# Latent attention: full 128-column tiles of plain and rotary q/k, and scores as float32r products in half-array pairs

### What does this kernel compute?

```python
q = (rmsnorm(c_q, q_norm) @ w_uq).reshape(b, s, 8, 64 + 32)
q_nope, q_pe = q[..., :64], q[..., 64:]
q = concatenate([q_nope, axial_rope(q_pe, row, col)], -1)
kv = (rmsnorm(c_kv, kv_norm) @ w_ukv).reshape(b, s, 8, 64 + 64)
k_nope, v = kv[..., :64], kv[..., 64:]
k_pe = axial_rope(k_rope[:, :, None, :], row, col)       # one key part for all heads
k = concatenate([k_nope, broadcast_to(k_pe, (b, s, 8, 32))], -1)
out = blocked_attention(q, k, v, (64 + 32) ** -0.5)      # 4 blocks of 128 queries, 512 keys
```

### What does the change do?

The host lays the weights out anew: the plain columns of all heads side by side, the rotary columns of four heads side by side, and the shared key's 32 columns four times over. A q or k tile is then 128 columns: four plain q tiles (two heads each), two rotary q tiles (four heads each), four plain k tiles, one rotary key tile. The rotary tiles are woven into the memory units, as are their three rotations, each over 128 partitions. All parts are split into high and low. The scores of two heads are made together: six float32r products for each head, over 64 rows each, the two heads on the two halves of the array and into two banks. The scores of both units of a pair now stand at the first of the two steps. The copies by GpSimd are gone.

```diff
@@ plan
-    for step in ("q0", "q1", "k0", "k1", "q2", "rotate", "k2", "q3", "end", "k3", "k4", "k5",
-                 "q4", "q5", "k6", "q6", "q7", "k7"):
...
+    j = job("kr", 0, P, KB)
+    woven += [[("tile", "ssq", ("kv",), None, 0)]] + pieces("kpe", (), j, KB, 2)
+    woven[-1].append(("end", j))
     norms = [("norm", "kv", n) for n in range(NORM_PARTS + 2)]
...
+    j = job("uq", NA_W, 256, Q_RANK // P)
+    pe_parts = pieces("uqpe", (0, 0), j, 3, 1) + pieces("uqpe", (1, 1), j, 3, 1)
+    pe_parts[-1].append(("end", j))
+    woven += [[("latent", 0, 3)] + pe_parts[0]]
+    woven += [[norms[n]] + pe_parts[n + 1] for n in range(5)]
     weave(0, range(mem, mla + DRAIN), woven)
+    steps += [norms[5], ("latent", 3, 5)]
+    j = job("uq", 0, NA_W, Q_RANK // P)
     j_kv = job("ukv", 0, 1024, KV_RANK // P)
+    for g in range(4):
+        tile("uq", (g,), j)
+    steps += [("end", j), ("pe_split",)]
+    for g in range(4):
+        tile("uk", (g,), j_kv)
@@ tensor
-                    pe.matmul(SC[u % 3][:], q_mla[:, 2 * g + hp, rows], k_mla[:, 2 * g + hp, :],
-                              start=True, stop=True).then_inc(score_done, 1)
+            def mla_scores(u):
+                _, g, qb, _ = UNITS[u]
+                if u + 1 >= 3:
+                    pe.wait_ge(exp_done, u - 1)
+                rows = slice(P * qb, P * qb + P)
+                qp, kp = (qp_hi[g // 2], qp_lo[g // 2]), (kp_hi[g % 2], kp_lo[g % 2])
+                products = [(qn_hi[g], kn_hi[g]), (qn_hi[g], kn_lo[g]), (qn_lo[g], kn_hi[g]),
+                            (qp[0], kp[0]), (qp[0], kp[1]), (qp[1], kp[0])]
+                for n, (q, k) in enumerate(products):
+                    for hp in range(2):
+                        part = slice(64 * hp, 64 * hp + 64)
+                        last = pe.matmul(SC[(u + hp) % 3][:], q[part, rows], k[part, :], start=(n == 0), stop=(n == 5))
+                        if n == 5:
+                            last.then_inc(score_done, 1)
...
-                            pe.wait_ge(kpe_spread, MLA_HEADS)
...
+                            pe.wait_ge(pe_ready, 4)
+                            wait_read(pe, acc_at["uk", 3] + 1)
+                        if UNITS[u][0] == "mla":
+                            if UNITS[u][3] == 0:
+                                mla_scores(u)
@@ scalar
+                if st[0] == "pe_split":
+                    act.wait_ge(rotated, 3)
+                    act.wait_ge(latent_ready, 10)
+                    for i in range(2):
+                        act.activation(kp_hi[i][:], k_rot[:], ACT.Copy, scale=half_mask[:, i:i + 1]).then_inc(pe_hi, 1)
+                    for i in range(2):
+                        act.activation(qp_hi[i][:], q_rot[i][:], ACT.Copy).then_inc(pe_hi, 1)
@@ vector
+            def rotate(dst, src, b, use):
                 swap = [16 * (q // 16) + (q % 16 + 8) % 16 for q in range(32)]
+                link(dve.stream_shuffle(rope_b[:], src, swap))
+                link(dve.tensor_tensor(rope_b[:], rope_b[:], rope_cs[:, 1, :], ALU.mult))
+                dve.tensor_tensor(rope_a[:], src, rope_cs[:, 0, :], ALU.mult).then_inc(acc_free[b], 1)
+                dve.wait_ge(acc_free[b], use)
+                dve.tensor_tensor(dst, rope_a[:], rope_b[:], ALU.add).then_inc(rotated, 1)
...
+                elif kind in ("kpe", "uqpe"):
+                    if kind == "kpe":
+                        dve.wait_ge(rope_in, 32)
+                        dve.wait_ge(acc_done, y_acc[3] + 1)
+                    dve.wait_ge(acc_done, a + 1)
+                    rotate(k_rot[:] if kind == "kpe" else q_rot[args[0]][:], ps[:], bank_of[a], use_of[a] + 1)
                 elif kind == "uq":
...
+                    minus_hi(qn_lo[args[0]][:], ps[:], qn_hi[args[0]][:]).then_inc(acc_free[bank_of[a]], 1)
+                elif kind == "uk":
...
+                    dve.scalar_tensor_tensor(kn_lo[args[0]][:], ps[:], MLA_QK ** -0.5, kn_hi[args[0]][:].bitcast(F32),
+                                             ALU.mult, ALU.subtract).then_inc(acc_free[bank_of[a]], 1)
```

More of the change, by code:

```diff
@@ L190, in plan @@
     woven.insert(2, [("rope_load",)])
+    j = job("kr", 0, P, KB)
+    woven += [[("tile", "ssq", ("kv",), None, 0)]] + pieces("kpe", (), j, KB, 2)
+    woven[-1].append(("end", j))
     norms = [("norm", "kv", n) for n in range(NORM_PARTS + 2)]
[L192 to L195, removed]
+    j = job("uq", NA_W, 256, Q_RANK // P)
[3 more added lines that the diff above has]
+    woven += [[norms[n]] + pe_parts[n + 1] for n in range(5)]
     weave(0, range(mem, mla + DRAIN), woven)
-    steps.append(("latent", 3, 5))
-    j = job("uq", 0, 4 * MLA_QK, Q_RANK // P)
+    steps += [norms[5], ("latent", 3, 5)]
+    j = job("uq", 0, NA_W, Q_RANK // P)
     j_kv = job("ukv", 0, 1024, KV_RANK // P)
-    j_q = [j, job("uq", 4 * MLA_QK, 4 * MLA_QK, Q_RANK // P)]
-    for step in ("q0", "q1", "k0", "k1", "q2", "rotate", "k2", "q3", "end", "k3", "k4", "k5",
-                 "q4", "q5", "k6", "q6", "q7", "k7"):
[L204 to L212, removed]
+    for g in range(4):
[3 more added lines that the diff above has]
+        tile("uk", (g,), j_kv)
     woven = [[("tile", "vmla", (t,), j_kv, 0)] for t in range(TB)]
-    woven[-1] += [("end", j_kv), ("end", j_q[1])]
+    woven[-1] += [("end", j_kv)]
     weave(1, range(mla, mla + COPY_LAG), woven)
@@ L397, in build @@
         c_kv = at("c_kv", [P, 2, S], 162 * K)
-        k_pe = at("k_pe", [P, S], 166 * K)
+        k_rot = at("k_rot", [P, S], 166 * K)
         x_tok = at("x_tok", [P, TB, D], 168 * K)
@@ L407, in build @@
         ckv_lo = at("ckv_lo", [P, 2, S], 184 * K, F32R)
-        q_mla = at("q_mla", [MLA_QK, MLA_HEADS, S], 120 * K)
-        k_mla = at("k_mla", [MLA_QK, MLA_HEADS, S], 140 * K)
+        qn_hi = [at(f"qn_hi{g}", [P, S], (120 + 4 * g) * K, F32R) for g in range(4)]
+        qn_lo = [at(f"qn_lo{g}", [P, S], (122 + 4 * g) * K, F32R) for g in range(4)]
+        kn_hi = [at(f"kn_hi{g}", [P, S], (140 + 4 * g) * K, F32R) for g in range(4)]
+        kn_lo = [at(f"kn_lo{g}", [P, S], (142 + 4 * g) * K, F32R) for g in range(4)]
+        kp_hi = [at(f"kp_hi{i}", [P, S], (156 + 2 * i) * K, F32R) for i in range(2)]
+        kp_lo = [at(f"kp_lo{i}", [P, S], (160 + 2 * i) * K, F32R) for i in range(2)]
+        qp_hi = [at(f"qp_hi{i}", [P, S], off * K, F32R) for i, off in enumerate((136, 164))]
+        qp_lo = [at(f"qp_lo{i}", [P, S], off * K, F32R) for i, off in enumerate((138, 166))]
+        q_rot = [at(f"q_rot{i}", [P, S], (112 + 2 * i) * K) for i in range(2)]
         v_mla = at("v_mla", [P, TB, MLA_HEADS * MLA_V], 112 * K)
-        rope_cs = at("rope_cs", [MLA_QK, 2, S], 136 * K)
+        rope_cs = at("rope_cs", [P, 2, S], 136 * K)
         probs = [at(f"probs{i}", [P, S], (200 + 2 * i) * K) for i in range(3)]
         square = [at(f"square{i}", [P, S], (148 + 2 * i) * K) for i in range(3)]
-        rope_a = at("rope_a", [MLA_QK, S], 112 * K)
-        rope_b = at("rope_b", [MLA_QK, S], 114 * K)
+        rope_a = at("rope_a", [P, S], 116 * K)
+        rope_b = at("rope_b", [P, S], 118 * K)
         y_hi, y_lo = {}, {}
@@ L469, in build @@
         gain_t = at("gain_t", [P, 32], SM + 1024)
+        half_mask = gain_t[:, GAIN_ROWS:GAIN_ROWS + 2]
         stat = at("stat", [P, 64], SM + 1152)
@@ L500, in build @@
         sq_ready, latent_hi = sem("sq_ready"), sem("latent_hi")
-        latent_ready, rope_ready, kpe_spread = sem("latent_ready"), sem("rope_ready"), sem("kpe_spread")
+        latent_ready, rotated, pe_hi, pe_ready = sem("latent_ready"), sem("rotated"), sem("pe_hi"), sem("pe_ready")
         score_done, max_done, exp_done, p_ready, t_done = (sem(x) for x in ("score_done", "max_done", "exp_done", "p_ready", "t_done"))
@@ L518, in build @@
         fin_g_in, fin_sq, fin_root, fin_ready, out_done = (sem(x) for x in ("fin_g_in", "fin_sq", "fin_root", "fin_ready", "out_done"))
-        w_src = {"in": ins["w_in"][0], "mem_kv": ins["w_mem_kv"][0], "uq": ins["w_mla_uq"][0],
-                 "ukv": ins["w_mla_ukv"][0], "o_na": ins["w_o_na"][0], "o_mla": ins["w_o_mla"][0],
+        w_src = {"in": ins["w_in"][0], "kr": ins["w_kr"], "mem_kv": ins["w_mem_kv"][0], "uq": ins["w_uq_parts"],
+                 "ukv": ins["w_ukv_parts"], "o_na": ins["w_o_na"][0], "o_mla": ins["w_o_mla"][0],
                  "o_mem": ins["w_o_mem"][0], "out": ins["w_out"][0]}
@@ L739, in _ @@
             pool.memset(stat[0:1, 60:61], 0.0).then_inc(table_ready, 1)
[L741 to L745, removed]
             pool.wait_ge(gate_used, 3 * KB)
@@ L799, in _ @@
                     act.wait_ge(max_done, FIRST_UNIT["mem"])
-                    act.dma_start(rope_cs[NOPE:MLA_QK, 0, :], ins["rope_cos"]).then_inc(rope_in, 16)
-                    act.dma_start(rope_cs[NOPE:MLA_QK, 1, :], ins["rope_sin"]).then_inc(rope_in, 16)
+                    act.dma_start(rope_cs[:], ins["rope_cs"]).then_inc(rope_in, 16)
```

(82 more changed lines are left out.)

### Where does the old version spend its time?

The page is one execution under the profiler, slowest core; times in us unless marked ns, Lnnn a source line. Parts: engine busy times, 40 slices in busy tenths (PEclk is TensorE's granted clock), DMA queues, the critical chain, the costliest instruction groups (busy, mean ns, idle before and its releaser), DMA issues.

```text
span 1102.4 us, 12393 instructions
## 1 busy us (share of the span) xinstructions
PE 979.3 (89%) x4909; PEld 586.2 (53%) x4909; DVE 452.0 (41%) x769; ACT 314.2 (29%) x566; POOL 42.6 (4%) x38
## 2 busy tenths in 40 slices
PE   5899999987899999999999189999997979798893
PEld 4789766744556888888876033333332323233231
DVE  3622678667665232435441813232322222323224
ACT  4623556652665332324332100110100001010002
POOL 0270000002000000000000000000000000000000
PEclk9999999999899999999999589999998999999897
DMA  9331211111100253232377579999999999999993
GB/s 299 126 114 58 77 39 28 53 60 39 53 25 1 89 143 115 77 114 77 115 321 327 229 306 425 429 382 431 427 429 427 428 427 429 426 431 428 428 425 115
DMA packets 55125, 258.36 MB, mean 234 GB/s; under 512 B 5197, under 2 KB 33642, under 8 KB 42538
## 3 DMA queue, kind: packets, MB, share of 16 engines
q1 hardware_dynamic: 53834, 253.43, 58.1%
q0 software_dynamic: 1152, 4.19, 1.1%
q10 hardware_dynamic: 96, 0.13, 0.0%
HBM read 253.55 MB, written 4.19 MB: 234 GB/s over the span
## 4 chain that ended last, share of the span: by engine, by line
PE 71%; DMA 12%; DVE 10%; ACT 3%; issue 2%; SPq 0%; DVEq 0%; ACTq 0%; POOLq 0%
PE bank L1237 15%; DMA down_w<-in_w_down 11%; PE bank L970 10%; PE bank L1262 10%; PE bank L972 10%; PE bank L971 10%; PE bank L1218 2%; PE bank L1034 2%; PE bank L992 2%; PE bank L1000 2%; PE bank L1087 1%; PE bank L1089 1%; PE bank L1088 1%; DMA w_raw<-in_w_mem_kv 1%; ACT w_hi L770 1%
## 5 line engine op out<-in xcount | busy, mean ns | idle before, releaser
L1237 PE MATMUL bank<-gu_w,xs_t 128*64 128x512 f32 x1024 | 229.7, 596 | 0.0
L1291 DVE TENSOR_TENSOR w_lo<-w_raw,w_hi 128x2048 fp32r<-128x2048 f32 (+5 forms) x71 | 97.3, 1374 | 143.9 <-ACT w_hi L770 143.7
L1262 PE MATMUL bank<-down_w,hidden_t 128*64 128x512 f32 x512 | 125.8, 646 | 29.0 <-DMA down_w<-in_w_down 22.3
L1237 PEld LDWEIGHTS bank<-gu_w,xs_t 128*64 128x64 f32 x1024 | 71.3, 137 | 139.9 <-issue 139.5
L970 PE MATMUL bank<-nt_hi,w_hi 128*128 128x512 f32 (+1 forms) x336 | 135.8, 404 | 3.6 <-DVE nt_lo L1431 1.9
L972 PE MATMUL bank<-nt_hi,w_lo 128*128 128x512 f32 (+1 forms) x336 | 131.2, 390 | 0.0
L971 PE MATMUL bank<-nt_lo,w_hi 128*128 128x512 f32 (+1 forms) x336 | 131.0, 390 | 0.0
L1262 PEld LDWEIGHTS bank<-down_w,hidden_t 128*64 128x64 f32 x512 | 38.4, 148 | 105.2 <-issue 76.4
L1516 DVE TENSOR_TENSOR h_tok<-bank,h_tok 128x512 f32<-128x512 f32 x128 | 79.3, 683 | 25.7 <-PE bank L1218 25.7
L770 ACT ACTIVATE w_hi<-w_raw 128x2048 fp32r<-128x2048 f32 (+5 forms) x71 | 80.1, 1133 | 7.5 <-PE bank L1089 6.4
L1533 DVE SCALAR_TENSOR_TENSOR ye_lo<-bank,slot_gain,ye_hi 128x512 fp32r<-128x512 f32 x16 | 12.0, 751 | 167.2 <-ACT ye_hi L952 167.2
(11 more groups left out here) (233 smaller groups left out, 1345.2 us busy)
## 6 DMA issues: line engine op xcount, KB each, us to landing
gu_w<-in_w_gate SPq DMA_DIRECT2D x32, 2048.0 KB, 22.4
gu_w<-in_w_up SPq DMA_DIRECT2D x32, 2048.0 KB, 28.9
down_w<-in_w_down SPq DMA_DIRECT2D x31, 2048.0 KB, 16.0
w_raw<-in_w_in SPq DMA_DIRECT2D x22, 1024.0 KB, 5.0
w_raw<-in_w_mem_kv SPq DMA_DIRECT2D x4, 1024.0 KB, 8.9
w_raw<-in_w_out SPq DMA_DIRECT2D x4, 1024.0 KB, 5.1
x_tok<-in_x SPq DMA_DIRECT2D x4, 512.0 KB, 11.3
w_raw<-in_w_o_na SPq DMA_DIRECT2D x2, 1024.0 KB, 5.1
```

The source lines that it names most:

```text
L1237: last = pe.matmul(bank[m][CAP * hf:CAP * hf + CAP, :], xs_t[:, 4 * c + k, rows], gu_w[i][2 * m + c][:, k, HALF * hf:HALF * hf + HALF], st ...
L1262: last = pe.matmul(bank[4][CAP * hf:CAP * hf + CAP, :], hidden_t[:, k, CAP * c:CAP * c + CAP], down_w[c][:, k, HALF * hf:HALF * hf + HALF] ...
L1291: dve.tensor_tensor(w_lo[j % 2][:, part], w_raw[j % 2][:, part], w_hi[j % 2][:, part].bitcast(F32), ALU.subtract).then_inc(w_lo_ready, end ...
```

### How long did it take before?

| what | value |
|---|---|
| time, median of 3 | 1107.31 us (1104.63 to 1109.2) |
| the profiled execution | 1104.22 us, its span 1102.4 us |
| TensorE, VectorE, ScalarE busy in the span | 89%, 41%, 29% |
| stretch 228.0 to 276.8 us (q and k tiles, rotations) | TensorE 38.22 us busy, VectorE 37.30, clock 0.97 |
| stretch 276.8 to 303.9 us (first latent units) | TensorE 23.61 us busy, VectorE 18.64, clock 0.87 |
| stretch 303.9 to 352.0 us (the other latent units) | TensorE 47.40 us busy, VectorE 32.79, clock 1.00 |

### What did the forecast say?

VectorE's rotations were taken to bound the stretch before the latent scores, a chain across engines the latent loop. 12 + 3 - 9 = 6 us saved gave 1101 us, between 1088 and 1113 us.

### What happened to the run time?

New time over old: 1.0031, so close to no change.

| | before | changed |
|---|---|---|
| median | 1107.19 us | 1111.04 us |
| spread over 20 runs | 1103.78 to 1112.10 | 1107.87 to 1115.04 |
| ratio to before | | 1.0031 (1.0020 to 1.0043) |
| profiled execution | 1104.22 us, span 1102.4 | 1112.55 us, span 1110.7 |
| TensorE, VectorE, ScalarE busy | 89%, 41%, 29% | 87%, 40%, 28% |

The change made the kernel slower by 3.4 us by the ratio, 2.2 to 4.8 us by its interval. The two profiled executions lie 8.3 us apart. Of that, 5.0 us exist already at the first memory score, ahead of everything that the change moves (202 against 197 us), behind a granted clock of 0.97 in the first 50 us of this execution.

A forecast was written before the change was run, and what follows sets the result against it.

The forecast's parts named there:

- The loop, 9 us: Latent loop: both heads' products enter the 4.11 us cycle, which grows by 0.59 us, 9 us over 16 cycles.
- half-array pairs overlap: Latent scores: half-array product pairs overlap, about 0.23 us per further pair, so six pairs take about 1.66 us.
- The ramp, 3 us: First latent units: one weight split less and perhaps less of the reduced clock, 3 us saved.
- The stretch ahead, 12 us: Key norm's end to first latent score, 42 us: VectorE drops some 8 us, waits between engines shrink, 12 us saved.
- The way to the other side: Clock falls in the loop, costing 15 us; the stage before keeps its waits, saving only 8 us: about 1112 us.

### Why was the prediction wrong?

It said faster, 1101 us (1088 to 1113), by three terms: 12 us off the stretch ahead of the latent scores, 3 us off the ramp of the first units, 9 us onto the loop. The kernel took 1111.04 us, inside the range, but moved the other way (ratio 1.0031, 1.0020 to 1.0043).

**The main cause:** the latent loop became longer, and the stretch ahead of it did not become shorter to pay for it. A cycle of two units went from 4.11 to 4.65 us, since the float32r products of both heads (1.63 us) now lie in the chain in which one head's score (1.07 us) lay before; with three of the six products left out the cycle was 3.95 us and the kernel 11 us faster than the changed one. From the start of the steady cycle to the next stage the traces show 6.1 us more. The stretch from the first memory score to the first latent score went only from 80.1 to 78.9 us, and about 5 us of what it should have gained went to a lower clock: with TensorE's waits filled by products that nobody reads the changed kernel became 5.0 us faster (ratio 0.9986), and a like filling (37 products in place of 60) did nothing for the kernel before (0.9995).

**The loop, 9 us: right in mechanism, a little large.** The cycle grew by 0.54 us where 0.59 was forecast. The traces show 6.1 us from the start of the steady cycle to the next stage, because only twelve of the sixteen cycles run at that pace (about 6.4 us; what drains behind them took 0.2 us less). The other four belong to the ramp, which had a term of its own. That half-array pairs overlap was right too: twelve products took 1.63 us, 0.23 us for each further pair.

**The ramp, 3 us: right in size.** It was 3.6 us shorter (23.0 to 19.4), with a clock of 1.00 in place of 0.85 and one weight split less, as forecast. The rotation of the last q tile, which had stood 2.4 us into the ramp, is gone too; the forecast did not have that. What each of the three was worth was not measured.

**The stretch ahead, 12 us: this step failed.** "VectorE thus drops some 8 us, and as the stretch also loses waits between the engines I take 12 us off its 42." Three things were wrong in it:
- VectorE's work fell by 4.9 us (54.15 to 49.27), not 8. The terms of that figure, 26 us of rotations less 9, 8 and 2 us, give 7; and of the nine rotations counted there, the last lay for 2.4 us behind the first latent score already (276.8 to 279.2 us).
- Less work on the leading engine was taken as time, and then more. With six rotations left out of the kernel before, VectorE had 11.1 us less, and the stretch was only 5.6 us shorter in the trace (the kernel 8.6 us by the ratio, 5.9 to 11.5). TensorE had waited for rotated q for 6.4 us in all: that row, which the prediction did not use, was nearer to the gain. For the 4 us that it added to VectorE's 8 for waits that would go, it named no wait.
- The waits didn't go, they changed. The 6.4 us for rotated q, in six waits of at most 3.3 us, and 4.0 us for the low part of c_q became 6.9 us for that low part (the key rotation and a weight split now stand ahead of it on VectorE), 3.8 us behind the low part of q, and 3.5 and 1.6 us behind the low part of k: 15.8 us in place of 10.4. The change also took 42 projection products out, which had filled such time. Behind these waits the granted clock was 0.57 at 240 to 250 us, 0.66 at 260 to 270 and 0.83 at 270 to 280; the products at half clock stood 0.43 us apart in place of 0.23.

With full clock the stretch was 74.5 us, 5.6 less than before, not far from VectorE's 4.9 us. So in place of 12 us the change was worth 5.6 us there, and 4.4 us of them went to the clock in the traces (5.0 by the ratios). Undoing one wait didn't help: with the k tiles put ahead of the rotary split (ratio 1.0039), or c_q's parts ahead of the key rotation (1.0033), the first stretch was 2.4 and 2.7 us shorter, and the stretch behind it 4.4 and 2.1 us longer, with other waits and the low clock in it.

**The way to the other side** named the two halves in the wrong places. The stage ahead did keep waits; but the clock fell there, and not in the loop: with TensorE busy for 66.97 of 76.40 us the loop's granted clock was 1.00. It gave 1112 us, near the 1111 measured, by luck: of its 8 us off the stage ahead 1.2 came, and the loop cost 6.1 us and not 15.

**A term not seen:** the first output product waits 0.7 us for a bank that the last gate reads. The number of tiles changed, and with it, by the program's plan, which of three banks comes up there; no run tested this. From the last gate to the first residual addition there are 16.2 us in place of 15.2, in every run with the changed plan.

The traces thus give -1.2 - 3.6 + 6.1 + 1.0 = 2.3 us, and the ratio 3.4 us (2.2 to 4.8). The rest, about 1 us, was not located. Behind the first residual addition, where both kernels do the same, the changed one took 538.6 us and the other 537.6; but the kernel before took 538.4 us there with its waits filled and 540.2 us with six rotations left out, so this can't be put down to the change.

The granted clock has two levels here, as products 0.23 and 0.43 us apart show (2.4 and 1.2 GHz). The Trainium skill, "TensorE: Matmul & The Clock Gate", section "What's actually happening", says that "the default state is throttled, and activity releases the throttle". The runs agree: with the waits filled by products without use the clock was 1.00, where it had been 0.87.

### What carries over to other kernels?

A gain on an engine that releases another is better sized by the waits that end on it than by its busy time. Here TensorE waited 6.4 us for rotations that kept VectorE busy for 26 us; with six of nine left out VectorE had 11.1 us less to do, and the stretch was 5.6 us shorter. What is won on one engine can also be lost in TensorE's clock where waits become longer (5.0 us here). In a pipeline with a chain of several engines, work put ahead of a chain member is paid in every cycle even if it is cheaper in sum: two scores that were 0.86 us of products each, one of them hidden, became 1.63 us with none hidden, and three pairs of products less took 0.70 us out of every cycle. Before taking one wait away, look where the next one will stand and what the clock is behind it.

### What did the runs show of the hardware that was not expected?

- Sixty products that nobody reads, about 14 us of TensorE time, made the kernel 5.0 us faster, by a granted clock of 1.00 in place of 0.87 over 78.9 us.
- Waits of about the same length were followed by different clocks, read over 10 us: 1.00 around a wait of 3.3 us and 0.83 behind one of 4.0 us in the kernel before; 0.83 around one of 3.5 us, 0.66 around one of 3.8 us and 0.57 behind one of 6.9 us in the changed kernel.
- Products over 64 rows on the two array halves into two banks overlapped in full in float32r, as the prediction had taken from the expert stage: 12 in 1.63 us, the same 0.23 us for a further pair as for one product over 128 rows. The Trainium skill, "TensorEngine Tiling (Array Packing)", section "Key Properties", says that different tiles can load weights and multiply in parallel; the traces agree.
- A stream shuffle or elementwise operation of VectorE took about the same time for 128 partitions (737 and 693 ns on average) as for 32 (732 and 714 ns).
